# Mixture-of-experts stage: load order apart from use order, seven sorted experts, a narrow expert last

## The edit

Slots 1 to 7 are now sorted, by falling number of rows; slots 0 to 3 are heavy and 4 to 7 light, so the last slot is a light one. Heavy steps are spread over all the light steps: three heavy steps lead in the order of use, and loads follow an order of their own (`LOAD0`) in which five lead. A load takes the slot of the chunk whose use it waits for. The picks now wait for the rows of the last heavy slot; the last light slot is scattered by matmuls over 64 rows. The tables of the sort are 7x7 instead of 6x6.

```diff
-    HEAVY, LIGHT = (0, 5, 6, 7), (1, 2, 3, 4)
+    HEAVY, LIGHT = (0, 1, 2, 3), (4, 5, 6, 7)
...
-    LEAD, TAIL = 5, 5
-    BETWEEN = ((0, 1, 2, 3, 5, 6, 7, 9, 10), (0, 2, 3, 5, 6, 7, 9, 10)) * 2
+    LEAD, LEAD_IN, SPAN, SPAN_IN = 3, 5, 44, 43
...
+    def woven(lead, first, span):
+
+        out, taken = sum(hs[:lead], []), lead
+        for n, step in enumerate(ls):
+            due = lead + min(max(n - first + 1, 0), span) * (len(hs) - lead) // span
+            out += step + sum(hs[taken:due], [])
+            taken = due
+        return out
+
+    MS0 = woven(LEAD, 0, SPAN)
+    LOAD0 = woven(LEAD_IN, 1, SPAN_IN)
...
-    SELECT_AT[5], SELECT_AT[7] = LIGHT[0], HEAVY[1]
+    SELECT_AT[3], SELECT_AT[7] = LIGHT[0], HEAVY[1]
...
+    LOADED = [AT[key] for key in LOAD0] + list(range(NM, 2 * NM))
+    SLOT, TURN, loads_into = {}, {}, [0] * RE
+    for q, n in enumerate(LOADED):
+        assert q < RE or q - RE in SLOT
+        SLOT[n] = q if q < RE else SLOT[q - RE]
+        loads_into[SLOT[n]] += 1
+        TURN[n] = loads_into[SLOT[n]]
+    SPLIT_AT = {}
+    for j, m in enumerate(HEAVY_CHUNKS):
+        if m > 2:
+            SPLIT_AT.setdefault(max(HEAVY_CHUNKS[j - RX] + 1, m - 4), []).append(m)
...
-                if (kind, i) == ("dn", NF - 1) and s in HEAVY[:-1]:
+                if (kind, i) == ("dn", NF - 1) and s in HEAVY:
...
-            pool.wait_ge(y_out_h, 16 * (len(HEAVY) - 1))
-            pool.wait_ge(y_out_l, 32 * len(LIGHT))
+            pool.wait_ge(y_out_h, 16 * len(HEAVY))
+            pool.wait_ge(y_out_l, 32 * (len(LIGHT) - 1))
...
+            def last_light_rows():
+
+                l = 0, E - 1
+                await_drained(l, "selT")
+                await_drained(l, "acc", 0)
+                for h in range(2):
+                    for t in range(NT):
+                        b = claim(l, f"sc{t}", h)
+                        r = slice(h * LC, (h + 1) * LC)
+                        for y in (ysb_hi, ysb_lo):
+                            ins = mm(ps[:, b, :], selT(1)[r, t, :], y[r, 0:4, :], start=(y is ysb_hi), stop=(y is ysb_lo))
+                        done(ins, l, f"sc{t}", h)
...
-                last_rows(0)
+                last_light_rows()
...
-                mid = slice(1, E - 1)
+                mid = slice(1, E)
...
                     if (s, kind, i) == (E - 1, "dn", NF - 1):
                         add_picked(2)
                         add_picked(3)
-                        for h in range(2):
-                            b = await_full(l, "acc", h)
-                            nh += 1
-                            dve.wait_ge(hi_part, nh)
-                            stt(ysb_lo[:, 4 * h:4 * h + 4, :], ps[:, b, :].rearrange("p (m n) -> p m n", m=4),
-                                gslot, ysb_hi[:, 4 * h:4 * h + 4, :], ALU.mult, ALU.subtract)\
-                                .then_inc(drained[b], 1)
+                        b = await_full(l, "acc")
+                        nh += 1
+                        dve.wait_ge(hi_part, nh)
+                        stt(ysb_lo[:, 0:4, :], ps[:, b, :].rearrange("p (m n) -> p m n", m=4),
+                            gslot, ysb_hi[:, 0:4, :], ALU.mult, ALU.subtract).then_inc(drained[b], 1)
```

More of the change, by code:

```diff
@@ L120, in program @@
     fills(1, "rank", (4,))
-    HEAVY, LIGHT = (0, 5, 6, 7), (1, 2, 3, 4)
+    HEAVY, LIGHT = (0, 1, 2, 3), (4, 5, 6, 7)
     LC = P // 2
-    Y_BASE = [LC * s + max(min(LC * s, LC), LC * s - LC * len(LIGHT)) for s in range(E - 1)]
-    Y_ROWS = Y_BASE[-1] + P
-    LEAD, TAIL = 5, 5
-    BETWEEN = ((0, 1, 2, 3, 5, 6, 7, 9, 10), (0, 2, 3, 5, 6, 7, 9, 10)) * 2
+    Y_BASE = [LC * s + min(LC * s, LC * len(HEAVY)) for s in range(E - 1)]
+    Y_ROWS = Y_BASE[-1] + LC
+    LEAD, LEAD_IN, SPAN, SPAN_IN = 3, 5, 44, 43
     def steps(slots, lag):
@@ L170, in program @@
             m = AT[s, "gu", i, 1]
-            LT_AT[m + 3] = s, i
+            after = [k for k in range(m + 1, m + 4) if MS0[k][0] in LIGHT and MS0[k][1] == "gu" and MS0[k][3] == 1]
+            LT_AT[after[0] if after else min(m + 3, AT[s, "dn", i, 0] - 1)] = s, i
     for s in LIGHT[::2]:
@@ L176, in program @@
             LGATHER_AT[m + half] = s, half
-    SELECT_AT = {m + 4: s + 2 for m, (s, half) in LGATHER_AT.items() if half and s + 2 in LIGHT}
+    SELECT_AT = {m + 4: min(s + 2, E - 1) for m, (s, half) in LGATHER_AT.items() if half and s != E - 1}
+    LIGHT_SELECTS = 2 * (len(LIGHT) // 2 + 1)
     for m, (s, half) in HGATHER_AT.items():
@@ L200, in program @@
     assert len(MS0) == len(MS1) == len(AT) == NM and RX == RS
+    assert sorted(LOAD0) == sorted(MS0)
+    LOADED = [AT[key] for key in LOAD0] + list(range(NM, 2 * NM))
[9 more added lines that the diff above has]
+            SPLIT_AT.setdefault(max(HEAVY_CHUNKS[j - RX] + 1, m - 4), []).append(m)
     def ends_pair(e, kind, i):
@@ L221, in last_scatters @@
     def last_scatters(pas):
-        for h, t, b in ((0, 0, 6), (0, 1, 7), (1, 0, 0), (1, 1, 1)):
+        for h, t, b in ((0, 0, 6 if pas else 4), (0, 1, 7 if pas else 5), (1, 0, 0), (1, 1, 1)):
             FILL[(pas, E - 1), f"sc{t}", h] = (b, nfill[b])
@@ L450, in program @@
         load_key, slot_of, is_light, ranks_kept = (bflat[:, 524 + 8 * i:532 + 8 * i] for i in range(4))
-        meets = bflat[:, 560:596].rearrange("p (a b) -> p a b", a=6)
-        order_f, order_i = bflat[:, 600:606], bflat[:, 608:614].bitcast(i32)
+        meets = bflat[:, 264:313].rearrange("p (a b) -> p a b", a=E - 1)
+        order_f, order_i = bflat[:, 600:607], bflat[:, 608:615].bitcast(i32)
+        in_last = bflat[:, 388:392].rearrange("p (t a) -> p t a", t=NT)
+        last_gates = bflat[:, 392:396].rearrange("p (t a) -> p t a", t=NT)
+        last_gate = bflat[:, 396:398].rearrange("p (t a) -> p t a", t=NT)
         slot_p, light_p, place_p = (bflat[:, 616 + 4 * i:620 + 4 * i].rearrange("p (t a) -> p t a", t=NT) for i in range(3))
@@ L455, in program @@
         row_counts = bflat[:, 904:912]
-        keyed = bflat[:, 912:948].rearrange("p (a b) -> p a b", a=6)
-        pos_mid = bflat[:, 948:960].rearrange("p (t n) -> p t n", t=NT)
+        keyed = bflat[:, 320:369].rearrange("p (a b) -> p a b", a=E - 1)
+        pos_mid = bflat[:, 372:386].rearrange("p (t n) -> p t n", t=NT)
         base_p = bflat[:, 640:644].rearrange("p (t a) -> p t a", t=NT)
@@ L494, in slot_raw @@
                 return raw_m[:, n % RM, :]
-            s = n % RE
+            s = SLOT[n]
             if s < RM:
@@ L672, in moe_loads @@
                 order = None
-                for m, (e, kind, i, c) in enumerate((MS0, MS1)[pas]):
-                    if pas == 0 and 0 < e < E - 1:
+                for m, (e, kind, i, c) in enumerate((LOAD0, MS1)[pas]):
+                    if pas == 0 and e:
                         if order is None:
                             sp.wait_ge(order_ready, 1)
-                            order = [sp.value_load(order_i[0:1, r:r + 1], min_val=1, max_val=E - 2) for r in range(E - 2)]
+                            order = [sp.value_load(order_i[0:1, r:r + 1], min_val=1, max_val=E - 1) for r in range(E - 1)]
                         weights = experts_d[bass.ds(order[e - 1], 1), FF.index((kind, i, c))]
@@ L680, in moe_loads @@
                         weights = experts_d[e:e + 1, FF.index((kind, i, c))]
-                    n = pas * NM + m
-                    sp.wait_ge(*raw_free(n))
-                    sp.dma_start(slot_raw(n, True), weights.rearrange("a p n -> (a p) n")).then_inc(moe_in[n % RE], 16)
+                    q = pas * NM + m
+                    n = LOADED[q]
+                    sp.wait_ge(*raw_free(q))
+                    sp.dma_start(slot_raw(n, True), weights.rearrange("a p n -> (a p) n")).then_inc(moe_in[SLOT[n]], 16)
             moe_loads(0)
@@ L789, in _ @@
                     pool.dma_start(y_rows[Y_BASE[s]:Y_BASE[s] + P, :], yrow[:, :]).then_inc(y_out_h, 16)
-                if (kind, i) == ("dn", NF - 1) and s in LIGHT:
+                if (kind, i) == ("dn", NF - 1) and s in LIGHT[:-1]:
                     b, k = FILL[(0, s), "acc", 0]
@@ L1391, in sel_transposes @@
                 pe.wait_ge(sel_ready, NT * selections(pas, e))
+                if pas == 0:
+                    pe.wait_ge(sel_light, NT * LIGHT_SELECTS)
                 b = claim(l, "selT")
                 for t in range(NT):
-                    ins = mm(ps[:, b, t * (P + 2):(t + 1) * (P + 2)], sel(t, e % 2), idg[:, t, :],
+                    ins = mm(ps[:, b, t * (P + 2):(t + 1) * (P + 2)], sel(t, pas and e % 2), idg[:, t, :],
                              start=True, stop=True)
@@ L1441, in streams @@
                     if s in LIGHT:
-                        pe.wait_ge(moe_in[m % RE], 16 * (m // RE + 1))
+                        pe.wait_ge(moe_in[SLOT[m]], 16 * TURN[m])
                         ins = light_chunk(l, m, kind, i, c, slot_raw(m, True))
@@ L1445, in streams @@
                             ins.then_inc(light_used, 1)
```

(67 more changed lines are left out.)

## The program it belongs to

```python
def moe_swiglu(x, router_w, router_b, w_gate, w_up, w_down):
    ...
    logits = (xt @ router_w) + router_b
    top_logit, top_e = lax.top_k(logits, TOP_K)      # 2 of 8 experts for each token
    gate = jax.nn.softmax(top_logit, axis=-1)
    ...
    # every expert, on the rows that chose it:
    #   (silu(x @ w_gate[e]) * (x @ w_up[e])) @ w_down[e], times the gate, added to the token's row
...
x = x + moe_swiglu(h, ...)
return rmsnorm(x, final_norm_g)
```

## Baseline

| what | value |
|---|---|
| median of 3 runs | 1412.78 us (1412.66 to 1413.94) |
| span of the profiled execution | 1412.4 us |
| PE busy | 1381.2 us (98%) |
| DVE busy, ACT busy | 896.2 us (63%), 691.4 us (49%) |
| HBM read | 411.86 MB |
| chain that ended last | PE 85%, DMA 9%, DVE 2% |
| one cast of a heavy chunk on ACT (L1650) | 1905 ns |
| one subtraction on DVE (L2143) | 2290 ns |
| DMA in slices 24 to 39 of 40 | 420 to 422 GB/s |

### One profiled run, no edit

One profiled execution on the slowest core, in us unless ns is written; L12 is line 12 of the kernel. 1 busy time (PEld: TensorE's weight loads), 2 busy tenths in 40 slices (PEclk: granted clock), 3 DMA queues, 4 the chain that ended last, 5 costly groups with the idle time before them and its releaser, 6 DMA issues.

```text
span 1412.4 us, 19239 instructions
## 1 busy us (share of the span) xinstructions
PE 1381.2 (98%) x7618; PEld 1071.4 (76%) x7618; DVE 896.2 (63%) x1041; ACT 691.4 (49%) x767; POOL 47.4 (3%) x81
## 2 busy tenths in 40 slices
PE   9999999999999999999999999999999999999996
PEld 8898888888888889888888666666676665566575
DVE  6788877655545769797778655444455454445377
ACT  6357653544344444773476534443335443444365
POOL 2000000000000000000100000000000000000003
PEclk9999999999999999999999999999999999999999
DMA  8635554455454545454588999999999999999993
GB/s 338 218 142 194 191 181 159 152 224 190 179 187 175 203 168 202 139 197 180 210 370 357 379 422 420 422 422 421 421 421 422 420 421 421 420 421 422 421 420 135
DMA packets 77344, 416.87 MB, mean 295 GB/s; under 512 B 8960, under 2 KB 9136, under 8 KB 43456
## 3 DMA queue, kind: packets, MB, share of 16 engines
q1 hardware_dynamic: 72864, 402.16, 71.4%
q0 software_dynamic: 3968, 12.81, 2.8%
q10 hardware_dynamic: 416, 0.60, 0.1%
HBM read 411.86 MB, written 3.67 MB: 294 GB/s over the span
## 4 chain that ended last, share of the span: by engine, by line
PE 85%; DMA 9%; DVE 2%; ACT 1%; issue 1%; SPq 1%; DVEq 0%; ACTq 0%
PE ps L897 23%; PE ps L1457 15%; PE ps L1196 9%; PE ps L1409 7%; PE ps L1467 6%; DMA raw_x<-experts_dram 6%; PE ps L874 5%; PE ps L885 5%; PE ps L1173 4%; PE ps L1420 3%; DMA late<-experts_dram 2%; DMA raw_m<-experts_dram 2%; PE ps L1371 1%; ACT w_hi L1650 1%; PE ps L1007 1%
## 5 line engine op out<-in xcount | busy, mean ns | idle before, releaser
L2003 DVE TENSOR_TENSOR w_lo<-raw_m,w_hi 128x2048 fp32r<-128x2048 f32 x113 | 257.6, 2288 | 111.0 <-ACT w_hi L1575 111.0
L1575 ACT CAST w_hi<-raw_m 128x2048 fp32r<-128x2048 f32 x113 | 214.6, 1907 | 126.0 <-PE ps L897 55.6
L2143 DVE TENSOR_TENSOR late_lo<-late,w_hi 128x2048 fp32r<-128x2048 f32 x75 | 170.5, 2289 | 75.1 <-ACT w_hi L1650 75.0
L897 PE MATMUL ps<-w_hi,hT_hi 128*128 128x512 f32 x464 | 183.2, 395 | 0.0
L897 PE MATMUL ps<-w_hi,hT_lo 128*128 128x512 f32 x464 | 181.0, 390 | 0.0
L897 PE MATMUL ps<-w_lo,hT_hi 128*128 128x512 f32 x464 | 180.8, 390 | 0.0
L1457 PE MATMUL ps<-w_hi,hT_hi 128*128 128x512 f32 x352 | 150.4, 427 | 15.7 <-DVE w_lo L2143 7.0
L1650 ACT CAST w_hi<-late 128x2048 fp32r<-128x2048 f32 x75 | 141.6, 1905 | 37.1 <-DMA late<-experts_dram 30.2
L1457 PE MATMUL ps<-w_hi,hT_lo 128*128 128x512 f32 x352 | 139.9, 398 | 0.0
L1457 PEld LDWEIGHTS ps<-w_hi,hT_hi 128*128 128x128 f32 x352 | 67.1, 191 | 58.9 <-issue 19.1
L897 PEld LDWEIGHTS ps<-w_hi,hT_lo 128*128 128x128 f32 x464 | 87.1, 188 | 18.5
(11 more groups left out here) (421 smaller groups left out, 2472.6 us busy)
## 6 DMA issues: line engine op xcount, KB each, us to landing
late<-experts_dram SPq DMA_DIRECT2D x152, 1024.0 KB, 22.8
raw_m<-dense_dram SPq DMA_DIRECT2D x226, 512.0 KB, 4.1
raw_m<-experts_dram SPq DMA_DIRECT2D x57, 1024.0 KB, 22.9
raw_x<-experts_dram SPq DMA_DIRECT2D x55, 1024.0 KB, 23.5
bias<-b_in_dram POOLq DMA_DIRECT2D x26, 256.0 KB, 5.8
late<-dense_dram SPq DMA_DIRECT2D x4, 512.0 KB, 10.1
raw_m<-front_dram SPq DMA_DIRECT2D x4, 384.0 KB, 4.4
raw_m<-front_dram SPq DMA_DIRECT2D x2, 768.0 KB, 7.4
```

Source lines behind the costliest of these rows:

```text
L897: ins = mm(ps[:, b, :], hT[a][:, k, t * P:(t + 1) * P], wsp[r][:, s, kk * W:(kk + 1) * W], start=(k == 0 and pa == 0), stop=(k == KT - 1 a ...
L1575: copy(w_hi[:, g % RS, :], slot_raw(g, False)).then_inc(hi_ready, 1)
L2003: tt(w_lo[:, g % RS, :], slot_raw(g, False), w_hi[:, g % RS, :], ALU.subtract)\
L2143: tt(lo_slot(n), slot_raw(n, True), hi_slot(j), ALU.subtract).then_inc(lo_ready, 1)
```

## Forecast, written ahead of the run

Loads were taken to bound the expert stage: last byte 1377, last heavy down chunk landing 1372 and ending 1379, picks' chain to 1399, output 12.3 us later, sum 1411 us; range 1403 to 1419.

## Timing with the edit

The kernel needs nearly the same time, 0.14% more.

| what | before | after |
|---|---|---|
| median of 20 runs each | 1413.68 us | 1415.43 us |
| ratio after to before | | 1.0014, 95% interval 1.0008 to 1.0021 |
| span of the profiled execution | 1412.4 us | 1414.9 us |
| last expert load issued, landed | 1359.1, 1385.1 us | 1355.1, 1381.9 us |
| last heavy down chunk ends on TensorE | 1399.8 us | 1384.7 us |

The kernel became slower by 0.14%, where 0.13% faster (1411 against the 1412.8 us then known) was forecast; 1415.43 us lies inside the range. The profiled execution of after is 1.2 us above the median of its runs (1416.6 us as timed), so the two traces differ by a little more than the medians.

The account below looks back on a forecast made before the run.

Parts of the forecast that it names:

- The expert stage is bounded by its loads: Expert stage: 264 chunks of 1.05 MB at 421 GB/s, about 2.49 us each, with DMA running full nearly throughout.
- The way to the other side: Last heavy down chunk: TensorE, not DMA, sets it at 1385, total 1417 us; slower by over 0.2% got 0.33.
- Slots free sooner, the loads get 2 us back: Expert loads: light steps after three heavy ones free slots sooner, giving 2 us back; last byte at 1377 us.
- The last expert byte arrived near 1379 us: End of loads in the kernel before: read from 387 GB/s over the last ten loaded microseconds, taken to end there.
- TensorE's backlog: Kernel before: TensorE ended its last down chunk at 1399.8 us, 21 us after the last expert byte; the change removes this.
- The last heavy down chunk lands 5 us before the last byte, cast, subtraction and matmuls end it at 1379: Third chunk from the end: lands at 1372; cast 1.9, subtraction 2.3 and matmuls 2.7 us end it at 1379.
- From there 20 us to the last addition: New chain: copy and issue 1.8, store about 3.5, four picks 11.3, landing 2, one addition 1.3 us, ending at 1399.
- From the last addition to the output 12.3 us: Kernel's end: 13.1 us before the change, 12.3 us with one remainder less at the end.

## Review

### Why the prediction was wrong

The changed kernel took 1415.43 us against 1413.68 before (ratio 1.0014, interval 1.0008 to 1.0021); 1411 was forecast, so slightly faster, and it became slightly slower. The main cause of the outcome: the changed order of use puts the last heavy expert's down chunk third from the end and makes the gathered rows ("picks") wait for it. Behind the last loads there now stands a chain of copy, store to DRAM, four gathers and four additions that nothing covers, and it gives back what the earlier loads and the shorter matmul tail had gained. Two runs show it. With only that wait taken away (the last heavy expert's rows left out of the gathers, zeros in their place) the kernel took 1409.3 us, 6.1 us less and 4 us below the kernel before. With the heavy steps packed tighter, so that 14 chunks follow the last heavy one, and all work kept, it took 1405.3 us, ratio to before 0.9945 (0.9929 to 0.9960). From the landing of the last load to the output it took 27.3 us before, 33.0 us in the changed kernel and 15.5 us in that one.

- "The expert stage is bounded by its loads": held up to the last chunks, with 421 GB/s from 780 to 1370 us in the changed kernel. At the last heavy down chunk the load and TensorE came out level: the chunk landed at 1377.0 and was ready for TensorE at 1381.56, and TensorE ended the light chunks before it at 1381.61. The way to the other side that was named, TensorE as the limit, with this chunk done at 1385 and 1417 us in all, was near in both numbers (1384.7 and 1415.4 us). Its reason, early stalls of TensorE, is not in the trace: TensorE was busy for 119.87 of the 120 us from 780 on. Which of the two limits alone would have set this chunk's end is open.
- "Slots free sooner, the loads get 2 us back": right, and rather more. The last load landed at 1381.9 instead of 1385.1, 3.2 us earlier. With the early light steps put back behind five heavy ones the last load landed 1.9 us later and the kernel took 1417.3 us, about 2 us more; the other 1.3 us are not explained by a run. The dip from 740 to 780 us, from which the gain was to come, hardly changed (350 to 356 GB/s); most came behind it, from 780 to 900 us (412 to 421 GB/s).
- "The last expert byte arrived near 1379 us": this was the step that failed. It was read from a mean rate of 387 GB/s from 1370 to 1380 us, as if the loads ended sharply there. The last load was issued at 1359.1 and took 26.0 us to land: 1385.1. From 1380 to 1390 us still 223 GB/s moved, part of them for the picks. So TensorE's backlog, put at 21 us, was 14.7 us, and there was less to take away. All points after it were built on that time.
- "The last heavy down chunk lands 5 us before the last byte, cast, subtraction and matmuls end it at 1379": the distance was right (1377.0 against 1381.9), the end was 1384.7, 5.7 us late. 5.0 us of this come from the step before and the rest from the way from landing to end, 7.7 us instead of 6.9, with 3.0 us for the twelve matmuls instead of 2.7.
- "From there 20 us to the last addition": it took 16.2 us (1384.7 to 1400.9). The store needed 3.0 us with no loads beside it, and the gathers were issued 1.3 us apart, not 2.9, so that their landing and not their issue set the pace. This gave 3.8 us back.
- "From the last addition to the output 12.3 us": it took 14.0. The multiplication of the last hidden slice stands behind the first addition on VectorE, so the last light down chunks came at 1396.0 and, after 10 us without work, at the lower clock (0.51 granted): 5.32 us for twelve matmuls, 2.73 us where the clock was at 1.00. This term is not the main cause: with those additions moved out of the way TensorE was done 13.4 us earlier and the time stayed at 1415.4 us.

The three errors sum to 5.7 - 3.8 + 1.7 = 3.6 us, which leads from the forecast sum (1411.3 before rounding) to the 1414.9 of the profiled execution. That 1415.4 lies inside the range owes something to luck: the chain was put 3.8 us too long, which covered most of what the loads were put too early. The chain itself was foreseen, and that it would eat most of the gain; what was missing is that it ate all of it. The backlog of TensorE before had hidden the gathers, though not for nothing: one of the four additions stood in its chain of waits, for 1.19 us (start, us, what).

```profile
1391.48 1.19 DVE xt L2533
```

How much of the 10 us the tighter packing gains by hiding the chain alone is not separated from its other effects. Store and gathers cost something even when hidden: in the tighter packing the last load landed 6.1 us later, about what their 2.6 MB cost at 421 GB/s. The Trainium skill, in "DMA: Bandwidth & Descriptors", section "Issuing engines are not separate DMA queues", says that DMAs of all issuing engines end up on the same 16 DMA engines and interleave; the trace agrees, with those 6.1 us for a store and gathers that GpSimd issued and loads that SyncE issued.

### What to carry to other kernels

When a backlog at the end of a stage is removed, look at what ran beside it nearly for free: here a store and four gathers. Place the producer of such a chain so early that its whole length fits before the last matmuls end, and take the length that it has beside running loads: here, from the issue of the store to the last addition, 31 us, against 15 us with the loads over. Count its bytes into the loads. Where a load and the engine that uses it come out level, as here at the last heavy chunk, making one of them quicker need not help. And take the end of a stream of loads from its last issue and time to landing, not from the mean rate of its last stretch.

### What the runs showed of the hardware

The same transfers differ widely by what runs beside them: the 512 KB store took 3.0 us from issue to landing with the loads over and 8.0 us among them; the gathers took at most 6.0 us with the loads over and up to 17.2 us among them. What they take from the loads then is about their bytes: with the heavy steps packed tighter the last load landed 6.1 us later, with 2.6 MB of store and gathers beside it, and with zeros in place of the last heavy rows 4.2 us later, with 2.1 MB of gathers; by the 421 GB/s of the loads these bytes are an estimated 6.2 and 5.0 us.

Issuing one gather took GpSimd 0.94 to 1.02 us in the changed kernel, with VectorE idle for most of it, and 2.1 to 2.9 us in the kernel before, where VectorE was busy with splits (the subtractions that make the remainders of the weights). In the kernel with zeros in place of the last heavy rows, three of four took 1.95 to 2.2 us beside splits, but the first took 1.03 us though a split ran beside most of it. Running loads are not what slows the issue: with the heavy steps packed tighter the gathers were issued beside them, with VectorE all but idle, in 0.94 to 1.03 us. That VectorE's work does is likely, but no run isolated it.

TensorE's granted clock went from 1.00 to 0.50, 2.4 to 1.2 GHz, while it had no work between 1385.6 and 1395.6 us, and was still 0.51 from 1395 to 1402 us when matmuls had begun again. In the kernel with zeros in place of the last heavy rows it had no work for 4.35 us, and 0.50 was granted when it began again. The changed kernel:

```profile
1386.00:1390.00 4.00, 0.00 (x0) 0.00 (x0) 0.00 (x0) 0.00 (x0) 0.77 (x2) 0.77 0.32 131
1390.00:1395.00 5.00, 0.00 (x0) 0.00 (x0) 0.97 (x1) 0.00 (x0) 3.46 (x4) 0.50 0.65 209
1395.00:1402.00 7.00, 5.79 (x13) 1.43 (x13) 4.37 (x5) 0.77 (x2) 0.00 (x0) 0.51 0.42 152
```

(Busy time by stretch.) Twelve light down matmuls took 5.32 us there and 2.73 us in the kernel with the first two additions moved behind the last hidden slice, where they followed other work. The Trainium skill, "TensorE: Matmul & The Clock Gate", section "What's actually happening", gives 1.2 GHz as the clock of an idle array and 2.4 GHz as that of a busy one; the trace agrees, with 1.00 granted while it worked up to 1385.6 us and 0.50 from 1390 to 1395 us, when it had no work.
